# Converting the first layer's weights during the first macro block, and finer, spaced expert casts

**Profile.** One profiled execution on the slowest core, in us unless ns is written; L12 is line 12 of the kernel. 1 busy time (PEld: TensorE's weight loads), 2 busy tenths in 40 slices (PEclk: granted clock), 3 DMA queues, 4 the chain that ended last, 5 costly groups with the idle time before them and its releaser, 6 DMA issues.

```text
span 4239.6 us, 50985 instructions; the slowest of 8 cores (4216.1 to 4239.6 us)
## 1 busy us (share of the span) xinstructions
PE 2924.3 (69%) x16020; PEld 1433.2 (34%) x16020; DVE 1593.6 (38%) x2812; ACT 1282.1 (30%) x1967; POOL 918.5 (22%) x1222
## 2 busy tenths in 40 slices
PE   0018697738738749757778777635299999999566
PEld 0004343413314314323334333212155555545333
DVE  2113454415415525434445534433122222222465
ACT  2222332313413412422432412323022232222354
POOL 1111121302202211121121111121233333332221
PEclk9999898869769779788789788756599999999899
DMA  9999384666387386286374261201466666666675
GB/s 280 324 306 187 96 189 130 93 101 164 95 84 175 109 70 158 89 104 144 116 112 131 89 102 56 80 2 50 141 228 237 248 239 231 229 243 246 212 261 194
DMA packets 209461, 672.33 MB, mean 159 GB/s; under 512 B 37792, under 2 KB 92448, under 8 KB 185376
## 3 DMA queue, kind: packets, MB, share of 16 engines
q1 hardware_dynamic: 145584, 344.95, 29.8%
q0 software_dynamic: 63616, 324.12, 28.5%
HBM read 611.82 MB, written 162.19 MB: 183 GB/s over the span
## 4 chain that ended last, share of the span: by engine, by line
PE 57%; DMA 11%; issue 9%; another core or an unknown queue 7%; DVE 7%; ACT 5%; POOL 3%; SPq 0%; DVEq 0%; ACTq 0%; POOLq 0%
PE psA L1202 7%; PE psA L1338 7%; PE psA L1341 7%; PE psA L1354 7%; PE psA L1179 5%; PE psA L1185 5%; DMA sb_ringA<-s_down 3%; PE psB L1294 3%; PE psA L1378 3%; PE psB L1242 2%; PE psA L1219 2%; DMA sb_ringA<-w_gu 2%; DMA sb_ringB<-s_o 2%; PE psT L1168 2%
## 5 line engine op out<-in xcount | busy, mean ns | idle before, releaser
L1456 ACT ACTIVATE sb_th<-psA 128x512 f32<-128x512 f32 (+1 forms) x496 | 282.2, 569 | 1132.0 <-PE psA L1179 535.4
L1622 DVE SCALAR_TENSOR_TENSOR sb_th<-sb_th,psA 128x512 f32<-128x512 f32 (+1 forms) x368 | 235.5, 640 | 930.4 <-PE psA L1341 619.9
L1202 PE MATMUL psA<-sb_ringA,sb_hm 128*128 128x512 bf16 x1408 | 355.0, 408 | 312.4 <-DMA sb_ringA<-s_down 282.7
L1179 PE MATMUL psA<-sb_uTA,sb_ringA 128*128 128x512 bf16 x1408 | 340.3, 385 | 50.5 <-DVE sb_hm L1627 35.9
L1185 PE MATMUL psA<-sb_uTA,sb_ringA 128*128 128x512 bf16 x1408 | 337.6, 383 | 0.0
L1202 PEld LDWEIGHTS psA<-sb_ringA,sb_hm 128*128 128x128 bf16 x1408 | 140.7, 104 | 492.2 <-issue 366.2
L1633 DVE TENSOR_TENSOR sb_h<-sb_h,psA 128x1024 f32<-128x1024 f32 x96 | 117.0, 1219 | 376.9 <-PE psA L1202 376.9
L1627 DVE SCALAR_TENSOR_TENSOR sb_hm<-psA,sb_th 128x512 bf16<-128x512 f32 (+1 forms) x368 | 237.5, 645 | 38.4
L1433 ACT ACTIVATE sb_sqb<-sb_h 128x1024 bf16<-128x1024 f32 x160 | 168.5, 1053 | 168.8 <-DVE sb_h L1598 47.1
L1179 PEld LDWEIGHTS psA<-sb_uTA,sb_ringA 128*128 128x128 bf16 x1408 | 135.1, 99 | 225.6 <-issue 77.7
L1145 PE MATMUL psA<-sb_poolA,sb_upool 128*128 128x128 bf16 x8 | 1.0, 305 | 293.3 <-DVE sb_upool L1592 293.3
(11 more groups left out here) (268 smaller groups left out, 5193.1 us busy)
## 6 DMA issues: line engine op xcount, KB each, us to landing
sb_ringA<-s_gu SPq DMA_DIRECT2D x176, 512.0 KB
s_we<-we POOLq DMA_DIRECT2D x48, 1024.0 KB, 20.1
sb_ringA<-s_down SPq DMA_DIRECT2D x88, 512.0 KB
sb_ringA<-w_gu SPq DMA_DIRECT2D x22, 1024.0 KB, 16.9
sb_ringA<-s_y SPq DMA_DIRECT2D x40, 512.0 KB, 6.3
sb_h<-x SPq DMA_DIRECT2D x32, 512.0 KB, 5.0
sb_ringB<-s_q SPq DMA_DIRECT2D x16, 1024.0 KB, 9.9
sb_ringA<-s_pg SPq DMA_DIRECT2D x32, 512.0 KB
```

The costliest lines, as they stand in the source:

```text
L1179: ins = pe.matmul(ps[:, 0, :], lhsT=buf[:, kc * 256:kc * 256 + 128], rhs=uT["A"][:, kc, :], start=(kc == 0), stop=(kc == 7))
L1202: ins = pe.matmul(ps[:, half, :], lhsT=hm[:, chunk(m, g, j) % NHM, s * 128:(s + 1) * 128], rhs=buf[:, c0:c0 + 512], start=(j == 0), stop=( ...
L1456: act.activation(out=th[n % 2][:, 0:w], in_=psA[A_SLOTS[un] % 2][:, 0, 0:w], func=AF.Tanh, scale=0.5).then_inc(*th_new.tick(un))
L1622: dve.scalar_tensor_tensor(out=th[n % 2][:, 0:w], in0=th[n % 2][:, 0:w], scalar=1.0, in1=ps[:, 1, 0:w], op0=ALU.add, op1=ALU.mult).then_in ...
```

**Starting point.**

- median of 3 runs: 4271.92 us (4250.74 to 4441.86)
- the profiled execution's own time: 4240.67 us
- span of its slowest core: 4239.6 us (cores: 4216.1 to 4239.6)
- TensorE (PE) matmuls busy: 2924.3 us, 69%
- VectorE (DVE), ScalarE (ACT), GpSimd (POOL) busy: 1593.6, 1282.1, 918.5 us
- weight loads of the loop before phase A: w_gu x22, w_down x11, ple_gate_w x8, w_q x4, w_o x4, w_kv x2, ple_w x2 in the span up to 290 us, 1024 KB each
- first matmul of the gate of block 0: 485.1 us
- first matmul of K/V of block 0: 501.1 us

**Reference program.**

```python
def reference(x, p, ...):
    for i in range(DEPTH):                    # DEPTH = 2
        if i == 0:
            h = h + pool_mixer(rmsnorm(h, pool_norm[i]), pool_w[i], pool_scale[i])
        else:
            k_sh, v_sh = shared_kv(h, kv_norm, w_kv, k_norm, cos, sin)
            q = (rmsnorm(h, attn_norm[0]) @ w_q[0]).reshape(b, s, N_HEADS, HEAD_DIM)
            q = apply_rope(rmsnorm(q, q_norm[0]), cos, sin)
            h = h + sliding_sink_attention(q, k_sh, v_sh, sinks[0]) @ w_o[0]
        u = rmsnorm(h, ffn_norm[i])
        if i == 0:
            h = h + swiglu(u, w_gu[0], w_down[0])             # 1024 -> 2 x 2816 -> 1024
        else:
            h = h + moe_swiglu(u, router_w[0], router_b[0], we_gu[0], we_down[0])   # top 2 of 8
        gate = jax.nn.sigmoid(rmsnorm(h, ple_gate_norm[i]) @ ple_gate_w[i])
        h = h + gate * (p[i] @ ple_w[i])
    return h
```

**Modification.** The loop before phase A is gone. A unit "cvt" is put into phase A's order for each of the 55 pieces. SyncE loads the float32 piece into one of five staging places (three from the 16th piece on, one for the last nine; they lie in buffers that blocks 1 and 2 fill later); ScalarE and VectorE convert it straight into the slot of the ring, or of the Q/K/V buffers, that TensorE reads in block 0; and GpSimd's queue stores it from there to scratch for the later blocks. The weights of the output projection and of layer 1's gate go to scratch alone, and the loads of blocks 1 and 2's tokens come later. The expert casts become 96 of 64 rows each, with elements of 512 columns, at even distances over the "up" and "down" units of blocks 1 to 6, each held until TensorE has finished the third dense unit before its own. The schedule's constants change too: the lag of a token tile's reload behind its store (`X_LAG`), and the stretch over which Q/K/V and attention of the block before are spread (`QKV_DUE`, `ATT_DUE`).

```diff
-X_LAG = 24.0
-
-
-QKV_DUE, ATT_DUE, FRONT_DUE, BACKLOG = 0.2, 0.8, 0.3, 1.0
+X_LAG = 45.0
+
+STAGED_UNTIL = {1: (0, 1, 1), 2: (1, 1, 0)}
+
+
+QKV_DUE, ATT_DUE, FRONT_DUE, BACKLOG = 0.35, 1.0, 0.3, 1.0
...
+def conversions():
+    place = {u: i for i, u in enumerate(ORDER_A)}
+    def reader(name):
+        return {"up": ("upa",) + name[1:], "downw": ("downa",) + name[1:3] + (0,), "plew": ("ple", 0, 0, 0),
+                "pg": ("ple", 0, name[2] if name[0] == "pg" else 0, 0)}[name[0]]
+    first = [(r, name) for r, (name, _) in enumerate(RING) if name[1] == 0]
+    out = []
+    for r, name in first:
+        at = place[reader(RING[r - 2][0])] if r >= 2 else 0
+        out.append((max(at, place[RING[r - NRA][1]] + 1 if r >= NRA else 0), ("ring", r)))
+    for k in range(2):
+        out.append((place[("tr", "N", 0, "a", 0)], ("kv", k)))
+    for half in range(2):
+        for k in range(2):
+            out.append((place[("kv", 0, 0)], ("q", half, k)))
+    for k in range(4):
+        out.append((place[("upa", 1, 0, k)], ("o", k)))
+        out.append((place[("upa", 1, 0, 4 + k)], ("pg1", k)))
+    out.append((place[("upa", 1, 1, 0)], ("plew1",)))
+    return sorted(out, key=lambda v: v[0])
...
+N_FIVE = 15
+N_THREE = next(n for n, name in enumerate(PIECES) if name[0] in ("o", "pg1", "plew1"))
+def staged_in(n):
+    return n % 5 if n < N_FIVE else (n - N_FIVE) % 3 if n < N_THREE else 0
...
+def with_conversions():
+    due = {}
+    for at, name in CONVERTED:
+        due.setdefault(at, []).append(("cvt", name))
+    for i, u in enumerate(ORDER_A):
+        yield from due.get(i, [])
+        yield u
...
 def sync_loads():
     out = []
     for i, (name, _) in enumerate(RING):
-        free = AT[RING[i - NRA][1]] if i >= NRA else -1
-        out.append((free, i, ("ring", name)))
+        if name[1] >= 1:
+            out.append((AT[RING[i - NRA][1]], i, ("ring", name)))
+    for n in range(len(PIECES)):
+        old = staged_before(n)
+        out.append((AT[("cvt", PIECES[old])] if old is not None else -1, -10, ("stage", n)))
     for m in range(NM):
         late = lambda u: AT[u] if m else -1
-        out.append((late(("kv", m - 1, NSUB - 1)), -4, ("kvw", m)))
+        if m:
+            out.append((late(("kv", m - 1, NSUB - 1)), -4, ("kvw", m)))
         for half in range(2):
-            out.append((late(("oproj", m - 1, NSUB - 1, 1)), -3 + half, ("qw", m, half)))
-            out.append((AT[("q", m, NSUB - 1, 1)], -3 + half, ("ow", m, half)))
+            if m:
+                out.append((late(("oproj", m - 1, NSUB - 1, 1)), -3 + half, ("qw", m, half)))
+            out.append((max(AT[("q", m, NSUB - 1, 1)], AT[("cvt", ("o", 3))] + 4 if m == 0 else 0), -3 + half, ("ow", m, half)))
         out.append((late(("rope", m - 1, NSUB - 1, "k")), -1, ("cs", m)))
         for s in range(NSUB):
-            out.append((stored(m - 3, s) if m >= 3 else -1, -20 + NSUB * m + s, ("x", m, s)))
-    return [v for _, _, v in sorted(out)]
+            free = stored(m - 3, s) if m >= 3 else AT[("up",) + STAGED_UNTIL[m]] if m else -1
+            out.append((free, -20 + s, ("x", m, s)))
+    return [v for _, _, v in sorted(out, key=lambda v: v[:2])]
...
-CASTS = {}
-for _i, _u in enumerate(v for v in ORDER_A if v[0] == "up" and v[3] % 3 == 0):
-    if _i < 6 * NE:
-        CASTS[_u] = _i
+NCAST = 12 * NE
+DENSE = [v for v in ORDER_A if v[0] in ("up", "down") and 1 <= v[1] < NM - 1]
+CASTS = {DENSE[3 + i * (len(DENSE) - 3) // NCAST]: i for i in range(NCAST)}
+CAST_AFTER = {u: DENSE[DENSE.index(u) - 3] for u in CASTS}
...
+        h_flat = [hT[i][:].rearrange("p a b -> p (a b)") for i in range(3)]
+        stage_f = [h_flat[2][:, 0:STG], h_flat[2][:, STG:2 * STG], QT[:].rearrange("p a b -> p (a b)").bitcast(F32), h_flat[1][:, 0:STG], h_flat[1][:, STG:2 * STG]]
...
+        def piece(n):
+            name = PIECES[n]
+            half = None
+            if name[0] == "ring":
+                w = RING[name[1]][0]
+                place = ring_flat[name[1] % NRA]
+                if w[0] == "up":
+                    j = FFN_GROUPS[w[2]][0] + w[3]
+                    return w_gu_d[:, j, :], 8, 256, (G_FFN0, 0), place, s_gu[:, j, :]
+                if w[0] == "downw":
+                    r0, nr, nc_, gain, src, dst = FFN_GROUPS[w[2]][0] + w[3], 2, D, None, w_down_d, s_down
+                elif w[0] == "plew":
+                    r0, nr, nc_, gain, src, dst = 0, 2, D, None, plew_d[0], s_plew[0]
+                else:
+                    r0, nr, nc_, gain, src, dst, half = 4 * w[3], 4, 512, (G_PG0, 4 * w[3]), pgw_d[0], s_pg[0], w[2]
+            elif name[0] == "kv":
+                r0, nr, nc_, gain, src, dst = 4 * name[1], 4, 512, (G_KV, 4 * name[1]), w_kv_d, s_kv
+                place = ringB[0][:, name[1] * STG:(name[1] + 1) * STG]
+            elif name[0] == "q":
+                r0, nr, nc_, gain, src, dst, half = 4 * name[2], 4, 512, (G_Q, 4 * name[2]), w_q_d, s_q, name[1]
+                place = ringB[1 + half][:, name[2] * STG:(name[2] + 1) * STG]
+            else:
+                r0 = 2 * name[1] if len(name) > 1 else 0
+                nr, nc_, place = 2, D, stage_f[1].bitcast(BF16)[:, leaves(n) * STG:(leaves(n) + 1) * STG]
+                gain = (G_PG1, r0) if name[0] == "pg1" else None
+                src, dst = {"o": (w_o_d, s_o), "pg1": (pgw_d[1], s_pg[1]), "plew1": (plew_d[1], s_plew[1])}[name[0]]
+            cols = slice(0, nc_) if half is None else slice(half * 512, (half + 1) * 512)
+            return src.rearrange("(r p) n -> p r n", p=128)[:, r0:r0 + nr, cols], nr, nc_, gain, place, dst[:, r0:r0 + nr, cols]
+        def halves(n):
+            src, place = stage_f[staged_in(n)], piece(n)[4]
+            return [(src[:, 0:1024], place[:, 0:1024]), (src[:, 1024:2048], place[:, 1024:2048])]
+        def store_of(n):
+            name = PIECES[n]
+            return ring_st[name[1] % NRA] if name[0] == "ring" else kvq_st[name] if name in kvq_st else stage_st[leaves(n)]
...
-            for i, (kind, src, _, n, ncols, _, _) in enumerate(pieces):
-                k = i % 4
-                if i >= 4:
-                    sp.wait_ge(*cvt_act.by(i - 4))
-                    sp.wait_ge(*cvt_dve.by(i - 4))
-                sp.dma_start(out=stage_f[k][:, 0:n * ncols].rearrange("p (r n) -> p r n", r=n),
-                             in_=src if kind == "rows" else src.unsqueeze(1)).then_inc(*stage_in[k].tick(i))
-            for k in range(4):
-                sp.wait_ge(*stage_st[k].by(last_store[k]))
-            sp.wait_ge(*cvt_act.by(len(pieces) - 1))
-            sp.wait_ge(*cvt_dve.by(len(pieces) - 1))
             for load in SYNC_LOADS:
-                if load[0] == "x":
+                if load[0] == "stage":
+                    n = load[1]
+                    k = staged_in(n)
+                    old = staged_before(n)
+                    if old is None:
+                        if k >= 3:
+                            sp.wait_ge(*setup_dve.by("wpool"))
+                    else:
+                        sp.wait_ge(*cvt_act.by(PIECES[old]))
+                        sp.wait_ge(*cvt_dve.by(PIECES[old]))
+                    src, nr, nc_ = piece(n)[0:3]
+                    if nr == 8:
+                        sp.dma_start(out=stage_f[k], in_=src).then_inc(*stage_in[k].tick(PIECES[n]))
+                    else:
+                        sp.dma_start(out=stage_f[k].rearrange("p (r n) -> p r n", r=nr), in_=src).then_inc(*stage_in[k].tick(PIECES[n]))
...
-            for i, (kind, _, dst, n, ncols, _, _) in enumerate(pieces):
-                k = i % 4
-                pool.wait_ge(*cvt_act.by(i))
-                pool.wait_ge(*cvt_dve.by(i))
-                pool.dma_start(out=dst if kind == "rows" else dst.unsqueeze(1),
-                               in_=stage_b[k][:, 0:n * ncols].rearrange("p (r n) -> p r n", r=n)).then_inc(*stage_st[k].tick(i))
             last_tab = None
             for un in ORDER_A:
+                if un[0] == "cvt":
+                    n = index(un[1])
+                    _, nr, nc_, _, place, dst = piece(n)
+                    pool.wait_ge(*cvt_act.by(un[1]))
+                    pool.wait_ge(*cvt_dve.by(un[1]))
+                    if nr == 8:
+                        src = place
+                    else:
+                        src = place.rearrange("p (r n) -> p r n", r=nr)
+                    pool.dma_start(out=dst, in_=src).then_inc(*store_of(n).tick(un[1]))
                 if un in CASTS:
-                    r0 = CASTS[un] * 128
-                    pool.dma_start(out=s_we[r0:r0 + 128, :], in_=we_d[r0:r0 + 128, :]).then_inc(*cast_st.tick(CASTS[un]))
+
+                    r0 = CASTS[un] * 64
+                    pool.wait_ge(*fill_done.by(CAST_AFTER[un]))
+                    pool.dma_start(out=s_we[r0:r0 + 64, :].rearrange("r (c n) -> c r n", n=512),
```

(107 more changed lines are left out.)

117 lines of the change are left out of this document (47 added, 70 removed).

**Effect.** Change in run time: -5.0%.

The changed kernel takes 4165.37 us in the median of three runs (4045.76 to 4275.03), the kernel before 4271.92 us. The ratio is 0.9504, with a 95% interval of 0.9443 to 0.9565: 5% faster, where the prediction had 10%.

What follows compares the result with a forecast made beforehand. The prediction took DMA to bound two stretches, the conversion loop at the start and the later waits for the ring's down weights. It summed 4250 - 225 - 200 = 3825 us, likeliest 3830, with 8 chances in 10 between 3720 and 3990.

Steps and rivals of the forecast that it cites:

- 225 at the start: Start of the kernel: block 0's gate through at about 255 us against 500, 245 us gained, less 20 beside block 1.
- the second term: TensorE's waits for the ring's down weights: shorter casts, no longer in groups, would give back 200 of 252 us.
- 20 us for the pieces that are converted beside block 1: Block 1: loading the other pieces beside it was charged 20 us, leaving a net gain of 225 us.
- The estimate by bytes: Block 0: 38 MB of float32, 19 MB of stores, 2 MB of tokens; about 195 us at 302 GB/s, behind 45 us.
- The clock between the gate of block 0 and the last dense matmul: TensorE's mean clock of 0.83 in the stretch with the ring waits was expected to stay.
- The new order of attention and token loads: Attention spread wider was expected to move little; the 62.0 us on VectorE's transpose inputs would stay untouched.
- The fear that eight times as many packets would starve the ring: Every block: dearer casts plus conversion traffic cause 252 us more waits; with no start gain, about 4500 us; slower: chance 0.01.

**Why the prediction was wrong by half.**

The forecast was 3830 us, as 4250 less 225 at the start and 200 in the blocks. The fastest run took 4045.76 us. The start came as said; the second term was wrong in its cause.

**What made the kernel faster: the conversion runs under block 0.** On core 1 the first matmul of block 0's gate came at 261 us, where it had come at 515. That is 254 us; the prediction had 245. Core 1 gained more than most: over the eight cores that matmul came at 475 to 518 us before and at 254 to 269 after, 241 us earlier in the mean. 19 us are given back in the steady stretch, from there to the last "up" matmul of the dense blocks (2115 for 2096 us), 12 from there to the first expert matmul and 3 in the rest, which leaves core 1's whole difference of 220 (4216.1 to 3996.0 us). The prediction had charged 20 us for the pieces that are converted beside block 1. That the stretch grew by 19 does not confirm it, for its waits changed both ways as well: those for the ring fell by 37 us, those for the output projection's weights rose by 24. In block 0 the DMA engines ran at a share of 0.91 with 294 GB/s, and TensorE still found 132 us of matmuls in those 178. The estimate by bytes over the 302 GB/s measured in the old start (59 MB in 195 us, behind 45 us of setup) was a good one, with some luck: the rows show 66 MB moved by 261 us, and the prediction added 15 us to its sum of 240 without saying for what.

**One part of that was not in the sum.** The estimate took for granted that block 0 has the queues to itself. With the old casts put back into the changed kernel the first gate matmul came at 342 us: eight casts of the old scheme fall into block 0, and the new scheme keeps them out. That is 81 of the 254 us, and all that the new casts were seen to bring; the steady stretch was 2109 us with old casts and 2115 with new. Eight old casts read and write 25 MB, which at 302 GB/s is 83 us, an estimate that fits the 81.

**The step that failed: "I expect 200 of the 252 us back" from shorter, spaced casts.** The prediction had looked into one long wait for the ring's down weights, seen casts in the queue and 75 GB/s, and taken the casts for the cause. It read the few bytes as bandwidth to spare, while the two queues held the engines for 86% of that time, the queue of the casts for 53.7% and that of the loads for 32.3%. The waits begin after the bursts of eight indirect scatters, of 128 entries of 4 bytes each, with which GpSimd writes a block's routing into the token list. With those of blocks 0 to 6 moved behind the last dense matmul and everything else as in the changed kernel, TensorE on core 1 waited for no ring load at all (195.0 us before), the steady stretch fell from 2115 to 1839 us, and the time to 0.9100 of the kernel before. With the same move on the kernel before, whose casts are long and grouped, the waits fell from 232.1 to 23.0 us and the ratio was 0.9607. So the bursts of scatters and not the form of the casts made the waits, before and after the change, and the change left them alone. The whole term of 200 us was mis-placed: shorter, spaced casts gave nothing of it.

**The casts lengthen the waits.** With 94 of 96 left out the waits fell from 195.0 to 53.7 us and the steady stretch to 1992 us, so that the casts are there matters, though their form doesn't. They are traffic that has to pass while a burst holds everything up, and they are held up themselves: with the scatters moved away, the same long casts of the kernel before landed in 26.9 us at the longest, where it had been 63.7. Their form matters little for their throughput: across the steady stretch the engines moved 117 GB/s at a share of 0.61 before and 133 at 0.71 after, 192 and 187 GB/s for a full share. With what the casts read, which the view leaves out (84 and 101 MB), the two are 257 and 254 GB/s, an estimate. The Trainium skill (DMA: Bandwidth & Descriptors, "Why small descriptors are slow (HBM only)") has a fixed cost per packet and per descriptor, which weighs at 256 bytes. At this kernel's 512 elements to a row the two pairs of numbers show next to none of it.

**Where it could have been seen.** Two rows of the kernel before spoke against the casts. On core 1 its last cast was issued at 2044.3 us, yet between 2480 and 2520 us the core moved only 38 GB/s, with 0.02 MB in GpSimd's queue. And in the chain of waits of core 7 the rows ahead of the wait of 69.47 us from 847.74 us are the list scatters from 798.85 to 808.13 us. The prediction read the queues inside the wait and not what had been issued ahead of it.

**The rest of the forecast.** The clock between the gate of block 0 and the last dense matmul stayed (0.84 before, 0.83 after), as was said, but it was not a constant of the kernel: with the scatters of blocks 0 to 6 moved behind the last dense matmul it was 0.88, and matmuls were busy for 33 us less. The new order of attention and token loads moved little, as said: with the schedule's old constants the ratio was 0.948 for 0.950. The fear that eight times as many packets would starve the ring did not come true: the run's packets rose from 209461 to 299814, and the ring waits fell by 37 us.

**What stays open.** Why the scatters of 4-byte entries slow the other packets was not tried; nor was a form of the list that avoids them. That it is not the scatters of all the cores together can be read from the changed kernel's trace, each core's time counted from its own start. Core 1 began its bursts of block 0 and of block 5 at 640.86 and 2240.76 us, core 5 at 666.88 and 2325.93, so 26 and 85 us later, and no one shift of the time axis brings both together. Each time core 1 is fast again while core 5 is slow (columns: us, busy us of the engines, granted clock, DMA share, GB/s; a share can pass 1, as a packet counts whole where it begins). Core 1, then core 5:

```profile
701.00:727.00 26.00, 16.47 (x83) 7.83 (x83) 10.76 (x18) 3.75 (x6) 4.86 (x5) 0.88 1.03 213
2326.00:2376.00 50.00, 50.00 (x233) 22.70 (x232) 20.07 (x26) 5.98 (x10) 0.00 (x0) 1.00 0.51 162
```

```profile
701.00:727.00 26.00, 5.84 (x16) 1.99 (x16) 1.38 (x2) 1.11 (x2) 0.00 (x0) 0.57 1.19 13
2326.00:2376.00 50.00, 22.11 (x93) 9.30 (x91) 9.36 (x14) 3.58 (x6) 9.48 (x11) 0.77 0.97 40
```

So the slow stretch goes with a core's own burst, or with that of the core next to it: core 0 began these two bursts 4 us before core 1, and core 4 began 1 and 9 us before core 5, which is too close to tell apart.

**What to carry to other kernels.**

When a load takes many times its usual time at a busy share near one and few GB/s, look for the DMA issued just before the slow stretch, on any queue, and for a slow stretch in which the suspect is absent; the queue with the most bytes inside the stretch may be a victim too. Small indirect scatters to DRAM should be kept away from a stream that an engine waits on: held back to a stretch that loads little, or at least not in bursts (ratios 0.9100 and 0.9342 here, for 0.9504). And work that moves from a serial start to run beside the first block's compute can be priced by its bytes over the bandwidth measured in that start, if no other traffic is left in the window.

**What the runs showed of the hardware.**

- Eight scatters of 128 entries of 4 bytes went with a slow stretch of some 50 to 60 us of a core's DMA. In such a stretch of the changed kernel (2250 to 2290 us, core 1) ring loads of 512 KB landed in 53.4 us (median of the core: 11.6), at 31 GB/s with a busy share of 0.93: 90.9% for SyncE's queue, 1.3% for fetches of instructions and 1.0% for GpSimd's queue. A high share with few bytes is what slow packets look like in this profile.
- With nothing beside them the packets of 20 scatters went out at the pace of their issue, one scatter in 1.2 us, at a busy share of 1.9% (2140 to 2150 us). Behind them one fetch of instructions of 0.02 MB took some 19.7 us, and GpSimd stood for 32.93 us. With ring loads beside them the scatters' packets are held up too: in the changed kernel all eight of a burst had been issued by 2250.5 us, the loads were slow from 2240 us on, none of the scatters' packets went before 2252, and GpSimd's queue sent 227 packets between 2250 and 2290.
- The Trainium skill (DMA: Bandwidth & Descriptors, "Anatomy of one DMA — SWDGE (gpsimd) path") puts about 2 us of fixed cost on a DMA of GpSimd's queue, mostly the receipt of its last write, HBM being the slowest target. An estimate from that page for eight in a row, each done before the next, is 16 us. The slow stretch of some 50 us that goes with a burst of eight is three times that, and the measurement decides.
- A cast's rows of 512 elements in place of 4096 raised the packets of the whole run from 209461 to 299814, at nearly the same throughput for a full share (192 and 187 GB/s as the view counts).
- The DMA view counts of a DRAM-to-DRAM cast from float32 to bf16 only the bytes written: 94 casts of 0.52 MB less took 49.49 MB off it, while reads of memory fell by 98.57 MB.
